# Moving sixteen modulation half sums to the last down projection, and two pair splits ahead of a weight split

**Profile.** One profiled execution on the slowest core, in us unless ns is written; L12 is line 12 of the kernel. 1 busy time (PEld: TensorE's weight loads), 2 busy tenths in 40 slices (PEclk: granted clock), 3 DMA queues, 4 the chain that ended last, 5 costly groups with the idle time before them and its releaser, 6 DMA issues.

```text
span 1166.1 us, 24327 instructions
## 1 busy us (share of the span) xinstructions
PE 1142.9 (98%) x9336; PEld 1113.2 (95%) x9336; DVE 920.4 (79%) x1594; ACT 699.9 (60%) x1011; POOL 183.1 (16%) x233
## 2 busy tenths in 40 slices
PE   7999999999999999999999999999998999999997
PEld 6999999999999999999999999999987999999997
DVE  5898886788887878777888877679978778888643
ACT  6767774566665457876666643555875347666531
POOL 1000241111112200000111121102225101333200
PEclk9999999999999999999999999999989999999999
DMA  7564446655547854334555578566344754555540
GB/s 267 181 235 161 166 147 231 237 198 181 180 171 249 318 219 156 135 109 148 189 187 182 178 275 285 172 228 221 121 142 150 252 199 153 184 185 187 174 164 37
DMA packets 43714, 220.23 MB, mean 189 GB/s; under 512 B 8063, under 2 KB 12656, under 8 KB 22640
## 3 DMA queue, kind: packets, MB, share of 16 engines
q1 hardware_dynamic: 31552, 185.25, 45.2%
q0 software_dynamic: 9264, 30.94, 7.5%
q10 hardware_dynamic: 2816, 2.90, 0.9%
HBM read 217.97 MB, written 1.11 MB: 188 GB/s over the span
## 4 chain that ended last, share of the span: by engine, by line
PE 76%; DVE 16%; ACT 3%; issue 2%; DMA 2%; POOL 1%; ACTq 0%; DVEq 0%
PE ps L866 70%; DVE wl L566 5%; DVE work L2385 3%; ACT wh L552 2%; DMA ada_w<-in_w_ada 1%; DVE work L2233 1%; PE ps L1027 1%; DVE ada_w L2198 1%; PE ps_idle L1103 1%; DVE work L2978 1%; PE ps L1144 1%; PE ps L1147 1%; DVE m8s L2976 0%; DVE work L2211 0%; PE ps L1005 0%
## 5 line engine op out<-in xcount | busy, mean ns | idle before, releaser
L866 PE MATMUL ps<-xh,wl 128*128 128x256 f32 x1776 | 509.9, 287 | 1.9 <-DVE xl L2228 0.9
L866 PE MATMUL ps<-xl,wh 128*128 128x256 f32 x1776 | 503.4, 283 | 0.0
L866 PE MATMUL ps<-xh,wh 128*128 128x256 f32 x1776 | 503.2, 283 | 0.0
L566 DVE TENSOR_TENSOR wl<-raw,wh 128x2048 fp32r<-128x2048 f32 (+1 forms) x175 | 395.0, 2257 | 77.6 <-ACT wh L552 77.0
L552 ACT ACTIVATE wh<-raw 128x2048 fp32r<-128x2048 f32 (+1 forms) x178 | 333.2, 1874 | 97.3 <-PE ps L866 90.4
L866 PEld LDWEIGHTS ps<-xh,wl 128*128 128x128 f32 x1776 | 341.5, 192 | 9.6 <-issue 8.1
L866 PEld LDWEIGHTS ps<-xl,wh 128*128 128x128 f32 x1776 | 341.7, 192 | 0.6 <-issue 0.5
L866 PE MATMUL ps<-actr,wh 128*128 128x256 f32 x1888 | 341.9, 284 | 0.0
L866 PEld LDWEIGHTS ps<-xh,wh 128*128 128x128 f32 x1776 | 341.6, 192 | 0.0
L866 PEld LDWEIGHTS ps<-actr,wh 128*128 128x128 f32 x1888 | 295.6, 193 | 0.0
L866 PE MATMUL ps<-actr,wl 128*128 128x256 f32 x944 | 269.3, 285 | 2.8 <-DVE actr L3068 2.3
(11 more groups left out here) (274 smaller groups left out, 1086.7 us busy)
## 6 DMA issues: line engine op xcount, KB each, us to landing
raw<-in_up SPq DMA_DIRECT2D x66, 1024.0 KB, 4.9
ada_w<-in_w_ada POOLq DMA_DIRECT2D x62, 256.0 KB, 5.0
raw<-in_xbc SPq DMA_DIRECT2D x12, 1024.0 KB, 5.3
work<-in_w_ada POOLq DMA_DIRECT2D x34, 256.0 KB, 5.4
raw<-in_z SPq DMA_DIRECT2D x8, 1024.0 KB, 4.9
raw<-in_so SPq DMA_DIRECT2D x8, 1024.0 KB, 5.0
raw<-in_dn0a SPq DMA_DIRECT2D x8, 1024.0 KB, 5.0
raw<-in_dn1a SPq DMA_DIRECT2D x8, 1024.0 KB, 5.4
```

Source lines behind the costliest of these rows:

```text
L566: nc.vector.tensor_tensor(wl[:, b % RING, 0:n], raw[:, b % RING, 0:n], wh[:, b % RING, 0:n].bitcast(F32), ALU.subtract).then_inc(lo_done, 1)
L866: mm = nc.tensor.matmul(o, l, r, start=start and n == 0, stop=stop and n == 2)
```

**Starting point.**

| | before |
|---|---|
| median of three runs | 1166.04 us |
| span of the profiled execution | 1166.1 us |
| PE busy | 1142.9 us (98%) |
| PEld busy | 1113.2 us (95%) |
| DVE busy | 920.4 us (79%) |
| ACT busy | 699.9 us (60%) |
| POOL busy | 183.1 us (16%) |
| chain that ended last | PE 76%; DVE 16%; ACT 3%; issue 2%; DMA 2%; POOL 1% |
| L566 DVE, low half of a slab | 395.0 us, 2257 ns each |
| L2198 DVE, one half sum of `ada_w` | 42.5 us, x62, 694 ns each |
| L782 POOL, idle before its loads | 183.8 us, of it 180.5 behind L2198 |
| DVE, busy tenths of the last five of 40 slices | 8 8 6 4 3 |
| DMA, busy tenths of the last five of 40 slices | 5 5 5 4 0 |

**Task.**

```python
mod = jnp.dot(c_act, w_ada[l]) + b_ada[l]
sh1, sc1, ga1, sh2, sc2, ga2 = [m[:, None, :] for m in jnp.split(mod, 6, axis=-1)]
xn = rms_norm_2(h, g_mix[l]) * (1.0 + sc1) + sh1
proj = jnp.dot(xn, w_in[l]) + b_in[l]
q, k, v, qi, ki, wi, xr, yr, gate_a, gate_b = jnp.split(proj, cuts, axis=-1)
attn = dsa_attention(...)
rnn = rg_lru(...) * jax.nn.gelu(yr)
merged = (jax.nn.sigmoid(gate_a) * jnp.dot(attn, w_o_attn[l])
          + jax.nn.sigmoid(gate_b) * jnp.dot(rnn, w_o_rnn[l]))
h = h + ga1 * jnp.dot(merged, w_out[l])
xn = rms_norm_2(h, g_ffn[l]) * (1.0 + sc2) + sh2
up = causal_dwconv_2(jnp.dot(xn, w_up[l]), conv_ffn_w[l], conv_ffn_b[l])
val, gte = jnp.split(up, 2, axis=-1)
h = h + ga2 * jnp.dot(jax.nn.silu(gte) * val, w_down[l])
```

**Patch.** Eight of the slabs that carried half sums of the modulation (`gb2`, `gb3`, two each of `woa`, `wor` and `wout`) carry none now; the sixteen half sums, 80 to 95, stand at the first eight slabs of the last down projection `dn2`, whose result they scale. The ring of pieces has four places again from number 80 on, and GpSimd issues loads 82 and 83 ahead of its part of the last feed-forward net and 84 to 95 behind it. The columns 40 to 47 of `mod` are put together in pairs, each just ahead of the two tiles that use it. `pair_low(0)` stands ahead of the slab split `lo(gate_name(1), 0)` and `pair_low(3)` ahead of `lo(gate_name(7), 0)`, which were behind them before.

```diff
 ADA = {"so": 6, "dn0": 11, ..., "yr1": 1, "yr3": 1,
-       "gb2": 1, "gb3": 1, "woa": 2, "wor": 2, "wout": 2}
+       "dn2": 8}
 WIDE = 68
+LATE = 80

 def ada_slot(a):
-    return a % 4 if a < WIDE else a % 2
+    return a % 2 if WIDE <= a < LATE else a % 4
...
                 for a in range(first, last):
-                    back = 4 if a < WIDE + 2 else 2
-                    if a >= back:
+                    back = 2 if WIDE + 2 <= a < LATE + 2 else 4
+                    if a in (LATE + 2, LATE + 3):
+                        pool.wait_ge(al_done, 4)
+                    elif a >= back:
                         pool.wait_ge(ada_used, a - back + 1)
...
-            modulation_weights(WIDE + 2, 82)
+            modulation_weights(WIDE + 2, LATE + 2)
...
-            modulation_weights(82, 96)
+            modulation_weights(LATE + 2, LATE + 4)
             hidden_low(2)
+            modulation_weights(LATE + 4, 96)
...
                     if s % 3 == 2:
                         p = s // 3
+                        if scaled_by:
+                            scaled_by(p)
...
             head_weights(2)
+            pair_low(0)
             lo(gate_name(1), 0)
             gate_inputs(3)
-            pair_low(0)
             gate_scales(2)
...
             for h in range(3, 8):
                 if h < 7:
                     head_logits(h + 1)
+                else:
+                    pair_low(3)
                 lo(gate_name(h), 0)
...
-                if h % 2:
+                if h in (3, 5):
                     pair_low(h // 2)
...
-                modulation(24, 48)
+                modulation(24, 40)
...
             projected(0)
-            ada("wout", 0)
-            ada("wout", 0)
             projected(1)
...
-            ada("wout", 1)
             projected(3)
-            ada("wout", 1)
...
-            ffn(2, ("n5", ...), 5, lambda m: mod[:, 40 + m:41 + m])
+            ffn(2, ("n5", ...), 5, lambda m: mod[:, 40 + m:41 + m],
+                scaled_by=lambda p: modulation(40 + 2 * p, 42 + 2 * p))
```

More of the change, by code:

```diff
@@ L2293, in tiles_two, with residual3 @@
                 return lambda s: [(2 * s + t, PL.G[name] + 2 * s + t, t, 2) for t in range(2)]
-            def residual3(name, r, scale=None, to=None, whole=False, between=None):
+            def residual3(name, r, scale=None, to=None, whole=False, between=None, scaled_by=None):
                 added = []
@@ L2633, in constants, with ffn @@
                 step.add(V.tensor_scalar(sgs, vec("subln"), 1.0 - LAM_INIT, None, ALU.mult))
-            def ffn(f, norm_args, r, scale=None, to=None):
+            def ffn(f, norm_args, r, scale=None, to=None, scaled_by=None):
                 deferred = norm_args[0] in DEFERRED
@@ L2680, in ffn @@
                 repeat(dve, NF, stage, 1)
-                residual3(dn, r + 1, scale, to, f == 1, constants if f == 0 else None)
+                residual3(dn, r + 1, scale, to, f == 1, constants if f == 0 else None, scaled_by)
             ffn(0, ("n1",), 1, to="n2")
@@ L3182, in _ @@
             projected(7)
-            ffn(2, ("n5", [(6, lambda m: gs2[:, m:m + 1], lambda m: mod[:, 24 + m:25 + m])], 5, ("wout", 3)), 5, lambda m: mod[:, 40 + m:41 + m])
+            ffn(2, ("n5", [(6, lambda m: gs2[:, m:m + 1], lambda m: mod[:, 24 + m:25 + m])], 5, ("wout", 3)), 5, lambda m: mod[:, 40 + m:41 + m],
+                scaled_by=lambda p: modulation(40 + 2 * p, 42 + 2 * p))
             norm("n6", [(7, lambda m: vec("g_final", m), None)], 6)
```

**Outcome.** The edit hardly moved the run time (-0.31%).

The changed kernel takes 1162.55 us (median of 19 runs, 1159.21 to 1164.24) against 1165.81 us of the kernel before (19 runs beside it, 1162.14 to 1169.13). The ratio is 0.9969, 95% interval 0.9959 to 0.9979: 0.3% faster, 3.3 us in the median, where 7.7 us and 1158.5 us were forecast. The time fell inside the range given for it, 1154.5 to 1163.0 us; the gain was less than half of the forecast one. Executions of both kernels differ by several microseconds, and the traced one of before (1166.1 us) was longer than its kernel's mean span of 1164.6 us over 44 runs, while the traced one of after (1157.5 us) was among its shortest, mean 1160.0 us over 29. A span is about 1.7 us shorter than the device time of the same run.

The account below looks back on a forecast made before the run. TensorE was taken to bound the kernel nearly everywhere, held up by VectorE for 6.4 us in the gate-slab stage. The terms 4.0 + 2.2 - 1.0 + 2.5 gave 7.7 us gained: 1158.5 us, range 1154.5 to 1163.0, faster with 0.87.

Parts of the forecast that it names:

- the two last waits: Gate-slab stage: waits of the last head's transposes (1.9 us) and `woa` (2.3 us) shrink to a few tenths, 4.0 us gained.
- the new place: Last down projection: the moved half sums cost about 11 us of VectorE there, and TensorE should not notice.
- the late loads: Last down projection: late `w_ada` loads queue behind weight slabs, TensorE stalls some 1.5 us on each of eight, 1170 us; slower 0.03.
- the first pair: Transposes of head 2: the 2.2 us wait for the first pair's bank goes, about 1 us returns waiting for next head's weights.
- the clock: After both stops, granted clock 0.86 over 15 us and 0.90 over 17 us; 2.5 us of 3.8 lost should return.

**Why the prediction was too high.**

**What the change is worth, and why.** The kernel became 3.3 us faster in the median (ratio 0.9969), because sixteen half sums of the modulation left the stage of the gate slabs, where VectorE held TensorE up. With the half sums moved alone and both pair splits left in their old places the kernel took 1162.45 us. The whole change took 1162.55 us in the result and 1160.80 us in runs beside those; the intervals of the two ratios overlap (0.9948 to 0.9977 and 0.9940 to 0.9975). With the two pair splits moved alone it took 1168.98 us, 2.8 us more than the kernel before beside it (1166.17 us).

**Right: the two last waits.** The forecast said that the wait of the last head's transposes (1.9 us) and the wait of `woa` (2.3 us) would shrink to a few tenths once the `w_ada` load of 5.24 us and its half sums were gone, 4.0 us together. The first is 0.5 us in the trace of after, the second is gone: 3.7 us. The same holds with the half sums moved alone, so the last pair's new place had no part in it.

**Right: the new place is free.** The half sums were to be hidden in the last down projection, and the late loads were named as the way to lose. The last feed-forward net took 184.60 us with them and 184.59 without, and 184.59 us too in a long run of the changed kernel, 1162.0 us.

**Wrong: the first pair.** The forecast took the 2.2 us wait for the first pair's bank off and put 1 us back for the next head's weights, a gain of 1.2 us. It came back whole, 2.3 us at head 3: the term was too small by 1.3 us. In the trace with the half sums moved alone the waits of the stage add up to 2.4 us, with the pairs moved as well to 2.8. VectorE has the same list of work between the two places, whichever comes first. The chain after shows it:

```profile
851.93 0.71 DVE work L3023
852.66 0.44 DVE work L3025
853.19 0.44 DVE work L3023
...
854.71 0.57 DVE work L3052
855.31 0.61 DVE small L2760 x2
855.92 2.20 DVE wl L567
858.27 0.17 issue
858.44 0.36 DVE work L3064
858.79 0.14 issue
858.93 0.52 PE ps L1306 x3
```

Gate scales, logits and minima of head 3, a weight split of 2.20 us, and only then the weights for which TensorE waits. A trace of the kernel before with a full clock in this stretch shows the same from the other side: TensorE stands 1.9 us for the bank at head 2, and then comes to the transposes of head 3 without a wait:

```profile
858.96 0.37 PE ps L1302 x3
```

858.96 us there and 858.93 us after: one stop ahead of the two gate tiles or one behind them, at nearly the same end. TensorE's wait for its first load was 0.5 us longer in that trace (6.5 against 6.0), so the new order is in truth about 0.4 us behind, the same 0.4 us as above. In all, 3.6 us of waits went between the first trace of each kernel (6.4 less 2.8), where 5.2 were forecast.

**Wrong: the clock.** Behind two of the stops the granted clock had fallen below full, and the forecast counted 2.5 us of 3.8 as given back on top of the waits, from one trace, as if the falls were part of the kernel. They differ from run to run, and the traced run of before, 1.5 us longer than the mean, had two that cost, 5.1 us in all. Another trace of the same kernel took 1161.3 us against 1166.1 and 1166.7: its one fall in this stage, 1.7 us, lay ahead of the stop before `woa`, which shrank from 2.3 to 0.8 us, so it cost next to nothing. The changed kernel keeps a stop of 2.3 us at head 3, and with it the falls: three of its traces have the stop and the full clock behind it (1157.4 to 1158.3 us), the fourth has the stop and 3.45 us lost behind it (1162.0 us). Of 29 runs 13 had a clock of 0.998 or more. With that stop made 4.5 us long none of 12 had, and with it cut to 0.8 us five of six had, at 1158.83 us (few runs, but they point the same way).

**The sum again.** The shortest trace of before is 1161.3 us, a short one of after 1157.5 us. Of the 3.8 us between them 0.5 is the first load landing earlier (6.5 against 6.0 us of wait). The other 3.3 us are the waits, 4.6 less 2.8 us, and the fall of 1.7 us that the stop ahead of `woa` had taken up. The mean span lies 3.3 us above that trace before (1164.6 over 44 runs) and 2.5 us after (1160.0 over 29), so on this count the clock gave back 0.8 us, not 2.5. The granted clock by itself rose by more, from 0.9949 to 0.9973 in the mean, 2.8 us of 1164.6. The two agree if about 2 us of the clock that before lost lay where TensorE would have waited anyway. One trace of before shows such a fall; how often it happens was not measured, so the split of the 4.6 us between waits and clock stays open. The forecast added the full waits and the clock, 5.2 and 2.5 us, as if they were separate. The sum measured is 4.6 us in these mean spans and 3.3 us in the medians of the 19 runs beside each other. The difference of the two first traces, 8.6 us, was a long run against a short one.

The Trainium skill (TensorE: Matmul & The Clock Gate, section "What's actually happening") says that the number of slowed matmuls at the start of a kernel varies between runs of it. The traces here show such a variation in the middle of a kernel: behind a stop of 2.2 to 2.4 us the clock stayed full in three traces of the changed kernel, and in the fourth it was 0.77 over 15 us.

**What to carry to other kernels.**

When a wait is taken away by a new order on the engine that is waited for, follow that engine's list to the next thing it owes: if the list is no shorter, the wait moves. Shorten the list (as moving the half sums did), or put ahead what the other engine needs next (as with head 3's logits and weights ahead of a gate scale and a split: 1158.83 us against 1160.80 beside it). Don't add what a slow clock cost in one trace to the gain; take two or three traces of the kernel before, and ask whether the stop behind which the clock fell will really be gone.

**What the runs showed of the hardware that was not expected.**

A fall of the clock is not always paid. A granted clock of 0.87 over 13 us, 1.7 us of work, cost about nothing where a stop followed and took it up (0.8 in place of 2.3 us), while 0.77 over 15 us, 3.45 us of work, behind the last long stop of the stage made the run 4.6 us longer than the shortest trace of the same kernel (1162.0 against 1157.4), 0.5 us of that being the first load. The Trainium skill (TensorE: Matmul & The Clock Gate, section "Terms") gives the penalty as the throttled time times the share of the clock withheld. The second case is near that, 4.1 us for 3.45; the first is not, and there the measurement decides.

Not every fall stood behind a stop of the gate stage: the trace with only the half sums moved has one at about 143 us, where PE was busy throughout and had waited only once, 0.3 us, since 125 us:

```profile
140.00:150.00 10.00, 10.00 (x77) 8.53 (x77) 7.01 (x7) 7.60 (x8) 0.00 (x0) 0.83 0.53 182
```

What set that one off was not looked into.
